# Half of a gate product ahead of a branch, and a bias added in PSUM by DVE

### What does this kernel compute?

```python
w = jnp.where(mask[None], w_spatial, 0)                       # 4 heads, 128 x 128
mixed = jnp.einsum('hts,bcshd->bcthd', w, vp) + jnp.transpose(b_spatial)[None, None, :, :, None]
gmlp_out = u * mixed
h = x + jnp.concatenate([pool_out, gmlp_out], -1) @ w_out
hn = rmsnorm(h, g_ffn)
h = h + hier_moe(hn, ...)                                     # 32 experts, 2 of them per row
gate = jax.nn.sigmoid(rmsnorm(h, g_ple) @ w_ple_gate)         # 1024 x 1024
h = h + (p @ w_ple) * gate
y = rmsnorm(h, g_final)
```

### Which lines change?

Two things. The first eight (chunk, half) products of the first gate tile, which stood behind PE's branch, are issued ahead of it, behind the last mixing products; the block for further passes repeats them and the other engines wait for them in it. The first transposes of the next tile now come right behind the branch. And the spatial bias no longer opens each PSUM bank by a product of a row of ones with the bias row: the bias is loaded into all 128 partitions, the spatial products start their sums themselves, and DVE adds the bias to PSUM in three instructions before it multiplies by u. POOL's copy of the bias for the sample rows goes with it.

```diff
-        bsp = ring[0:1, 5, 3 * D:4 * D].rearrange("p (h c t) -> p h c t", h=NG, c=2)
+        bsp = ring[:, 5, 3 * D:3 * D + NG * P].rearrange("p (h t) -> p h t", h=NG)
...
-            pool.wait_ge(row_in_s, 32)
-            nc.gpsimd.tensor_copy(
-                bss.rearrange("p (h b l) -> p h b l", h=NG, b=DEC_B),
-                bsp[:, :, 0, 0:DEC_L].unsqueeze(2).to_broadcast([1, NG, DEC_B, DEC_L])).then_inc(bd_ready, 1)
...
-            for c in range(2):
-                mm(ps[:, c, :], ones[0:1, :], bsp[:, 2 * c:2 * c + 2, :, :].rearrange("p h c t -> p (h c t)"),
-                   start=True, stop=False)
-            mm(ps[:, SP_SAMPLE, 0:NG * NS], ones[0:1, :], bss, start=True, stop=False)
             for g in range(NG):
                 for c in range(2):
                     mm(ps[:, g // 2, (g % 2) * SEQ + c * P:(g % 2) * SEQ + (c + 1) * P],
-                       vt[:, c, g * P:(g + 1) * P], wsT[:, g, :], start=False, stop=g % 2 == 1 and c == 1)
+                       vt[:, c, g * P:(g + 1) * P], wsT[:, g, :], start=True, stop=True)
                 last = mm(ps[:, SP_SAMPLE, g * NS:(g + 1) * NS], vt[0:NS, 2, g * P:(g + 1) * P], bd[:, g, :],
-                          start=False, stop=g == NG - 1)
+                          start=True, stop=True)
...
                     mix_last(2, 1)
+
+                    pe.wait_ge(gate_in, 32)
+                    pe.wait_ge(cp2, 1)
+                    gate_products(0, FIRST_GATE).then_inc(gate_begun, 1)
                 return busiest
...
             over_pass(pe, one_pass, nothing, after_more)

-            pe.wait_ge(gate_in, 32)
-            for n, t in enumerate(LAST_ORDER):
...
+            turn_rows(1).then_inc(tr2, 1)
+            gate_products(0, REST_GATE)
+            pe.wait_ge(cp2, 2)
+            gate_products(1, FIRST_GATE)
+            turn_rows(2).then_inc(tr2, 1)
+            gate_products(1, REST_GATE)
+            pe.wait_ge(cp2, 3)
+            gate_products(2, slice(None))
...
-            for c in range(2):
-                act.dma_start(bsp[:, :, c, :], b_spatial).then_inc(row_in_s, 16)
+            act.dma_start(bsp, b_spatial.partition_broadcast(P).rearrange(
+                "q o h t -> q (o h) t")).then_inc(row_in_s, 16)
...
+            def add_bias():
+
+                dve.wait_ge(row_in_s, 16)
+                for b in range(2):
+                    out = ps[:, b, :].rearrange("p (h c t) -> p h c t", h=2, c=2)
+                    V.tensor_tensor(out, out, bsp[:, 2 * b:2 * b + 2, :].unsqueeze(2).to_broadcast([P, 2, 2, P]),
+                                    ALU.add)
+                out = ps[:, SP_SAMPLE, 0:NG * NS].rearrange("p (h b l) -> p h b l", h=NG, b=DEC_B)
+                link(V.tensor_tensor(out, out, bsp[:, :, 0:DEC_L].unsqueeze(2).to_broadcast([P, NG, DEC_B, DEC_L]),
+                                     ALU.add))
...
             dve.wait_ge(sp_s, 1)
+            add_bias()
             gate_u(0)
             gate_u(1)
```

More of the change, by code:

```diff
@@ L65 @@
 LAST_ORDER = (2, 0, 1)
+FIRST_GATE, REST_GATE = slice(0, KC), slice(KC, 2 * KC)
 ROUNDS = PAIRS + 1
@@ L157, in build @@
             b_row = sa("b_row", [P, NG + NE])
-            bss_row = sa("bss", [1, NG * NS])
-            sa("spacer", [P, 36])
+            sa("spacer", [P, 36 + NG * NS])
             ext = sa("ext", [P, NG, EXT])
@@ L204, in build @@
         mv = cols[:, 84 + 6 * TILES:84 + 8 * TILES].rearrange("p (t s) -> p t s", t=TILES)
-        bss = bss_row[:, :]
-        bsp = ring[0:1, 5, 3 * D:4 * D].rearrange("p (h c t) -> p h c t", h=NG, c=2)
+        bsp = ring[:, 5, 3 * D:3 * D + NG * P].rearrange("p (h t) -> p h t", h=NG)
         late_row = perm[:, TILES - 1].rearrange("p a b -> p (a b)")
@@ L330, in build @@
         scale2, half_f = sem("gate_scale"), sem("half_copied")
+        gate_begun = sem("first_gate_chunks_done")
         zeroed, comb_r, comb_s, comb_f = (sem(n) for n in (
@@ L521, in before_more @@
                 sp.wait_ge(h2_s, TILES)
+                sp.wait_ge(gate_begun, 1)
             def after_more():
@@ L790, in _ @@
             pe.wait_ge(ws_masked, 1)
-            pe.wait_ge(bd_ready, 2)
-            pe.wait_ge(row_in_s, 32)
+            pe.wait_ge(bd_ready, 1)
             pe.wait_ge(wsp_f, 2)
             pe.wait_ge(u_m, 1)
-            for c in range(2):
-                mm(ps[:, c, :], ones[0:1, :], bsp[:, 2 * c:2 * c + 2, :, :].rearrange("p h c t -> p (h c t)"),
-                   start=True, stop=False)
-            mm(ps[:, SP_SAMPLE, 0:NG * NS], ones[0:1, :], bss, start=True, stop=False)
             for g in range(NG):
@@ L1014, in after_more, with gate_products @@
                 pe.wait_ge(more_w, 48)
-            over_pass(pe, one_pass, nothing, after_more)
-            pe.wait_ge(gate_in, 32)
-            for n, t in enumerate(LAST_ORDER):
+                gate_products(0, FIRST_GATE)
+            def gate_products(n, which):
+                t = LAST_ORDER[n]
                 r = ROWS[t]
-                pe.wait_ge(cp2, n + 1)
-                for half, k in halves_by_chunk(t):
+                for half, k in halves_by_chunk(t)[which]:
                     w = ring[:, 3 + k // 4, (k % 4) * D + half * BLOCK:(k % 4) * D + (half + 1) * BLOCK]
@@ L1027, in _ @@
                         done.then_inc(gt_s, 1)
-                    if n < TILES - 1 and (half, k) == ((1, KC // 2 - 1) if t == TILES - 1 else (0, KC - 1)):
-                        turn_rows(n + 1).then_inc(tr2, 1)
+                return done
+            over_pass(pe, one_pass, nothing, after_more)
+            turn_rows(1).then_inc(tr2, 1)
[6 more added lines that the diff above has]
+            gate_products(2, slice(None))
         @block.scalar
@@ L1226, in before_more @@
                 act.wait_ge(cp2, 1)
+                act.wait_ge(gate_begun, 1)
             def after_more():
```

### What did one profiled run look like?

How to read it: one execution, slowest core, us unless ns; L and a number is a source line. 1 busy time by engine, 2 the same in 40 slices (tenths; PEclk the granted TensorE clock), 3 DMA queues, 4 the chain that set the end, 5 groups by cost and what they waited for, 6 DMA issues and landing times.

```text
span 691.6 us, 9028 instructions
## 1 busy us (share of the span) xinstructions
PE 655.9 (95%) x2867; PEld 454.2 (66%) x2867; DVE 551.8 (80%) x609; ACT 481.8 (70%) x442; POOL 136.7 (20%) x150
## 2 busy tenths in 40 slices
PE   9999999789999999999999999999999999998895
PEld 4566544367677676777777677776767676775342
DVE  3265123688999999999999999999999898997544
ACT  3200201659888989888898989889889788983343
POOL 4000000310141322313132231313223121310000
PEclk9998999999999999999999999999999999999998
DMA  9987913448999999999999999999999999968201
GB/s 295 390 294 313 390 42 130 173 167 330 402 410 426 413 428 417 428 406 417 427 408 428 411 429 410 412 429 405 428 409 427 402 415 425 426 258 330 104 15 61
DMA packets 31934, 237.41 MB, mean 343 GB/s; under 512 B 8644, under 2 KB 9996, under 8 KB 19109
## 3 DMA queue, kind: packets, MB, share of 16 engines
q1 hardware_dynamic: 26589, 231.33, 82.6%
q0 software_dynamic: 4352, 5.08, 2.2%
q10 hardware_dynamic: 976, 0.79, 0.4%
HBM read 231.76 MB, written 14.17 MB: 356 GB/s over the span
## 4 chain that ended last, share of the span: by engine, by line
PE 72%; DVE 15%; DMA 6%; issue 5%; ACT 1%; DVEq 0%; POOL 0%; SPq 0%; ACTq 0%; POOLq 0%
PE ps L917 16%; PE ps L918 15%; DVE lo L1602 8%; PE ps L932 8%; PE ps L920 7%; DMA ring<-in_w_eg_dram 6%; PE ps L1024 5%; PE ps L828 5%; PE ps L690 3%; PE ps L736 3%; PE ps L729 3%; PE ps L723 3%; DVE yo L1580 2%; PE ps L703 1%; PE ps L864 1%
## 5 line engine op out<-in xcount | busy, mean ns | idle before, releaser
L1142 ACT ACTIVATE hi<-ring 128x2048 fp32r<-128x2048 f32 x192 | 319.1, 1698 | 37.1 <-PE ps L918 15.7
L1602 DVE TENSOR_TENSOR lo<-ring,hi 128x2048 fp32r<-128x2048 f32 (+1 forms) x128 | 256.0, 2019 | 18.7 <-ACT hi L1142 9.5
L917 PE MATMUL ps<-hi,xr 128*128 128x512 f32 x448 | 193.6, 432 | 2.7 <-DVE lo L1602 2.1
L1602 DVE TENSOR_TENSOR lo_third<-ring,hi 128x1536 fp32r<-128x1536 f32 (+1 forms) x64 | 129.2, 2019 | 4.6 <-ACT hi L1142 4.6
L918 PE MATMUL ps<-lo,xr 128*128 128x512 f32 x320 | 126.4, 395 | 0.0
L631 POOL DMA_INDIRECT moe_rows<-yo,cur x30 | 57.5, 1917 | 312.5 <-DVE yo L1580 312.5
L917 PEld LDWEIGHTS ps<-hi,xr 128*128 128x128 f32 x448 | 84.8, 189 | 33.0 <-DVE lo L1602 7.4
L917 PE MATMUL ps<-hi,hr 128*128 128x512 f32 x224 | 91.2, 407 | 12.5 <-DVE lo L1602 9.1
L1151 ACT ACTIVATE gu<-ps 128x512 f32<-128x512 f32 x64 | 70.4, 1101 | 19.0 <-PE ps L920 19.0
L932 PEld LDWEIGHTS ps<-fold,gu 128*128 128x128 f32 x512 | 61.9, 192 | 19.0 <-issue 15.7
L918 PEld LDWEIGHTS ps<-lo,xr 128*128 128x128 f32 x320 | 60.8, 190 | 12.0
(11 more groups left out here) (244 smaller groups left out, 664.4 us busy)
## 6 DMA issues: line engine op xcount, KB each, us to landing
ring<-in_w_eu_dram SPq DMA_DIRECT2D x32, 2048.0 KB, 15.4
ring<-in_w_eg_dram SPq DMA_DIRECT2D x32, 2048.0 KB, 14.4
ring<-in_w_ed_dram SPq DMA_DIRECT2D x31, 2048.0 KB, 15.7
ring<-in_w_in_dram SPq DMA_DIRECT2D x2, 2048.0 KB, 17.4
ring<-in_w_out_dram SPq DMA_DIRECT2D x2, 2048.0 KB, 21.6
ring<-in_w_ple_gate_dram SPq DMA_DIRECT2D x2, 2048.0 KB, 11.6
moe_rows<-xg SPq DMA_DIRECT2D x1, 2560.0 KB, 8.6
more_rows<-xg SPq DMA_DIRECT2D x1, 2560.0 KB, 14.5
```

The costliest lines, as they stand in the source:

```text
L917: mm(out, parts, hi(u)[:, cut], start=begin, stop=False)
L1142: acti(hi(u), ring[:, u // 2, off:off + split(u)], ACT.Copy).then_inc(hi_ready, counted(u, first, last))
L1602: V.tensor_tensor(lo(u), ring[:, u // 2, off:off + split(u)], hi(u).bitcast(F32), ALU.subtract).then_inc(lo_ready, counted(u, first, last))
```

### How fast was the old version?

| what | value |
|---|---|
| time, median of 3 runs | 689.7 us (689.41 to 693.67) |
| the profiled execution: its time, and the span in the profile | 693.32 us, 691.6 us |
| PE busy | 655.9 us (95%) |
| DVE busy | 551.8 us (80%) |
| ACT busy | 481.8 us (70%) |
| share of PE in the chain that ended last | 72% |
| mean bytes moved | 343 GB/s |

### What was predicted before the run?

PE was taken to set the time in the mixer and the tail. Bias products 2.3, mixer clock 1 and moved gate products 1.7 sum to 5 us off 689.7, so 684.7 us, range 681.5 to 688.5.

### Faster or slower?

The kernel now needs 1.1% less time.

The changed kernel takes 685.29 us (median of 12 executions, 683.68 to 688.96), the kernel before 693.25 us on the same chips (12 executions, 689.16 to 695.33). The medians lie 8.0 us apart; the ratio, estimated over all executions, is 0.9894, with an interval of 0.9872 to 0.9917: 7.3 us faster, between 5.8 and 8.9. The first three executions of the kernel before, whose median of 689.7 us the prediction started from, held two of its faster ones.

What follows compares the result with a forecast made beforehand.

Steps and rivals of the forecast that it cites:

- The bias products go, 2.3 us: Mixer: PE's bias products of 1.91 and 0.43 us leave its chain of waits, 2.3 us less.
- shifts as a whole: Expert loop between mixer and tail: it moves as one piece, since its loads wait for PE.
- DVE's three additions don't delay PE: Mixer: three passes of about 0.7 us fit in the 5.71 us PE's next product runs before DVE's next result is needed.
- The feared delay of the mixer's last product: Mixer, part of the adverse case of 690.5 us: DVE's additions hold up its row scaling and PE's last product there.
- The clock in the mixer, counted with 1 us: Mixer: clock of 0.50 behind one-row products costs about 3.1 us; expected gone in part of the executions, 1 us counted.
- PE issues only a little ahead of what it computes, so the same pause may stand behind them: Tail: the 2.78 us branch pause may recur behind the moved gate products; 1.7 us expected of at most 2.78 + 1.7.
- My other reason: Tail: the pause behind the moved products should be shorter, as the loads have nearly ended by then; no separate size.
- The late turned rows of the second tile as a cap: Tail: DVE, late with its own additions, supplies the second tile's turned rows, which also caps the gain; no separate size.
- Within 1%: Whole kernel: changed time within 1% of the time before, given a chance of 0.76.
- faster by over 1%: Whole kernel: changed time more than 1% below the time before, given a chance of 0.22.

### Why was the prediction right in its time and wrong in its terms?

**The main cause.** The kernel became 7.3 us faster (ratio 0.9894, 0.9872 to 0.9917) by three terms of about the same size. PE sets the time at both places, and two things left its path: the one-row products of the spatial bias (1.91 + 0.43 = 2.34 us) and most of the pause at its branch (2.78 us before, 0.42 after: 2.36 us). The third is PE's clock, which spends less time at the lower of its two levels. Over 38 executions of the kernel before, span x (1 - mean granted clock) is 9.4 us on average, over 12 of the changed one 6.8 us: 2.6 us. The sum of the three is 7.3 us; the mean spans are 691.0 and 683.8 us, 7.2 us apart. That the first two act by themselves was shown by making each half alone: with DVE adding the bias, and nothing else, the kernel gained 2.8 us (1.5 to 4.2), with the gate products moved, and nothing else, 3.0 us (1.1 to 5.1). These add up to 5.8 us, and within their intervals to the 7.3. Part of each is clock: by mean spans, and without the low clock, the bias half gained 1.0 us and the gate half 2.0, where the traces have 2.34 and 2.36 us less on PE's path. So 2.3 us for the bias products is what left the chain, and not what this half alone returned. In its profile the stretch around the bias products was 5.6 us shorter, but the span only 2.4 us shorter: 1.5 us went to a lower clock in the products behind the mixer, 1.4 to the expert loop and 0.4 to the tail. The whole change lost only 0.5 us in the loop; why the loop differs stays open.

**The bias products go, 2.3 us: right for the chain.** The spatial products now begin where the u product ends, and the stretch has lost all 2.34 us. That the expert loop "shifts as a whole" held to 0.5 us in the changed kernel.

**DVE's three additions don't delay PE: right.** They were put at three passes of about 0.7 us and took 1.6 us together, and DVE still waited 1.82 us for PE's next product. The feared delay of the mixer's last product did not come.

**The clock in the mixer, counted with 1 us: the mechanism was right, the doubt about it partly right.** The profiled execution had 0.50 behind the one-row products for 6.4 us, and I discounted the 3.1 us to 1 because the median of three times was 4 us below the profiled one. The form of the products brings it: with the products computed twice in one-row form the kernel was 4.4 us slower, twice over all 128 rows 2.0 us slower, with no overlap between their executions, and the low clock cost 12.7 us on average in the first and 9.2 in the second. Only the first profile had the fall, with products of 1.15 us where the other has 0.64. But the fall isn't in every execution: 22 of the 38 of the kernel before had a mean clock of 0.985 or less, 1 of the 10 with the bias half alone, whose tail is the old one, and with the old bias products kept and only the gate products moved the profile showed none. With full-row products in place of one-row ones, at the same cost, the kernel gained 1.7 us (-0.3 to 3.9). So on average the fall is worth some 1.7 us by that run, with an interval that holds zero, and hardly the 3.1 of the profiled execution; the size stays uncertain. The Trainium skill, in "TensorE: Matmul & The Clock Gate", Part 1, says that the watch over the array's activity runs free and doesn't start anew with a kernel. The traces agree: the first products at the kernel's start took 4.26, 4.87, 5.05 or 5.49 us from one profile to the next, and the fall in the mixer comes and goes. With the one-row products once, the profile with it began with 4.26 us and the two without with 5.49; with the bias half alone a profile that began with 4.26 us has none.

**"PE issues only a little ahead of what it computes, so the same pause may stand behind them": the step that failed.** It made 1.7 us of what the trace shows as 4.1. PE's program ran further ahead than that. Where it was made to wait until the last additions were done, so that nothing was issued ahead of the branch, the next product came 3.8 us behind the wait, in a stretch without loads. That is the branch's cost in the one execution that shows it whole. In the kernel before it was partly covered by the mixing products, and 2.78 us stood out. Eight more products ahead of it, 3.58 us of work, cover nearly all the rest, and 0.42 us stand out; the start of what follows the branch moved by only 4.00 - 2.78 = 1.2 us against the last mixing product. So PE reached the branch about 1.0 us ahead of the end of its work in the kernel before and about 3.4 us ahead in the changed one, an estimate from these pauses and the 3.8 us. In the changed kernel the trace has the first moved weight load wait for the gate weights, which landed at about 638.7 us, 0.2 us ahead of it; what sets the 1.0 us in the kernel before isn't shown. My other reason, that the pause would be shorter as the loads had nearly ended, fell as well: with the loads over it was 3.8 us, and in all eight profiles, with loads running or not, the first product behind the branch came 2.6 to 2.8 us behind an instruction packet of the same DMA queue. With the pause gone the clock held at 1.00. The eight products took 3.58 us in both profiles in which they stand ahead of the branch, and 5.35 to 5.98 us in the six in which they stand behind it. The Trainium skill bears on both halves of this: "TensorE: Matmul & The Clock Gate" gives TensorE an engine queue of depth 64 in its table of specs, and "Runtime: NRT & Kernel Launch", section "Instruction fetch mechanics", says that a taken branch out of the fetched stretch makes the sequencer wait for a DMA fetch. The trace agrees with the first in so far as the 3.4 us ahead are nearly all of the 16 matmul records of the eight products, with 16 weight loads. It agrees with the second in so far as the 3.8 us hold two instruction packets and no load, one of them starting 2.65 us ahead of the next product; that the fetch is what takes the time fits all eight profiles, but no run took the fetch away and kept the branch.

**The late turned rows of the second tile as a cap: wrong.** The changed kernel's PE had no wait in its chain behind the 0.42 us up to its last product; the chain runs through its products alone.

**The sum.** 5.0 us were forecast from 689.7 us, and 7.3 us came from 693.25 us, so that 684.7 us forecast and 685.29 us measured agree by two misses that cancel. The median of three executions was 3.5 us too low for a kernel whose time spreads from 688.9 to 695.4 us, and I read its distance from the profiled execution as a sign that the typical execution has no fall of the clock. "Within 1%" had 0.76 and "faster by over 1%" 0.22; the ratio is 1.06% below 1, with an interval on both sides of that bound.

### What carries over to other kernels?

A branch in PE's program costs microseconds (3.8 here), and the cost is hidden by work that PE has been given before it: put independent products ahead of a branch, in place of behind it, and look at a pause in the trace as what is left uncovered. If PE must wait ahead of the moved products, the branch comes later too. One-row products, such as a bias by a row of ones, cost their own time and sometimes the clock of what follows them; let an engine with slack add the bias in PSUM, or give the products all rows. What leaves the chain early in a kernel need not arrive at its end (5.6 us in the mixer were 2.4 us of the span in one profile), so time each half. Where the time of a kernel spreads by 1%, take no median of three as its level, and compare the mean granted clocks of many executions before one profile is made a rule.

### What did the runs show of the hardware that was not expected?

PE's jump over the block of further passes took 3.8 us with nothing issued ahead and no load running. In all eight profiles the first product behind it came 2.6 to 2.8 us behind a packet of the instruction queue q8. DVE, which jumps over its own copy of the block, went on 0.5 us behind its last addition (647.78 to 648.30 us in the kernel before).

Whether PE's clock falls behind the one-row products depends on the execution. With the one-row products once, it fell in one of three profiles (the kernel before, but not the one with only the gate products moved or the one with the late branch); with them twice, in the one profile, and all 4 executions had a mean clock of 0.983 or less. The mean clock is that of the whole program, which has other falls: at 119.7 to 123.0 us the changed kernel has 0.50.
